# Hybrid decoder block on eight cores: where the low halves of the weights are subtracted and the head norms are squared

## The edit

Three things. `POOL_LO` and `DVE_LO` go, with one of the two semaphores: VectorE makes the low half of every piece, in the order of the list, and `wait_split` waits for the count n + 1. ScalarE makes the squares of the head norms with an activation (Square) instead of a product on GpSimd; the waits for `raw` and for the transposes of the job before go with it, and GpSimd keeps the `rms` part. And in the list `ssq` moves at some places: behind `kvout` for blocks 0 and 7, behind `turn` for blocks 1 and 6 (for block 1 also ahead of `rows` 3). GpSimd's product in `decay_rows` no longer waits for low halves.

```diff
-POOL_LO = [10, 13, 14, 16, 18, 20, 22, 24, 27, 29, 31, 34, 35, 38, 39, 41, 43, 47, 51, 57,
-           59, 63, 65, 67, 68, 71, 72, 75, 76, 78, 83, 87, 91, 95, 99, 102, 103, 107, 111, 115,
-           118, 119, 123, 127, 129, 131, 135, 136]
-DVE_LO = [n for n in range(len(PIECES)) if n not in POOL_LO]
...
-    tl += [("rows", 0), ("rows", 1), ("bias_prep",), ("x", 2), ("rows", 2), ("kv", 0, 5), ("kv", 0, 6), ("ssq", 0), ("kv", 0, 7), ("kvout", 0)]
+    tl += [("rows", 0), ("rows", 1), ("bias_prep",), ("x", 2), ("rows", 2), ("kv", 0, 5), ("kv", 0, 6), ("kv", 0, 7), ("kvout", 0), ("ssq", 0)]
...
-            beside[0], beside[2] = [("ssq", 1)], [("rows", 3), ("turn", "job", 0), ("x", 3)]
+            beside[0], beside[2] = [], [("turn", "job", 0), ("ssq", 1), ("rows", 3), ("x", 3)]
...
-            beside = {0: [("ssq", 6), ("rows", 8), ("turn", "job", 5)], 2: [("rows", 9)], 3: [("dup", 6)], 4: [SPLIT],
-                      5: [("aug_heads",), SPLIT], 6: [SPLIT, ("turn", "job", 6)], 7: [SPLIT, ("ssq", 7), ("kvout", 7)]}
+            beside = {0: [("turn", "job", 5), ("ssq", 6), ("rows", 8)], 2: [("rows", 9)], 3: [("dup", 6)], 4: [SPLIT],
+                      5: [("aug_heads",), SPLIT], 6: [SPLIT, ("turn", "job", 6)], 7: [SPLIT, ("kvout", 7), ("ssq", 7)]}
...
-            if n in POOL_LO:
-                eng.wait_ge(w_lo_pool, POOL_LO.index(n) + 1)
-            else:
-                eng.wait_ge(w_lo_dve, DVE_LO.index(n) + 1)
+            eng.wait_ge(w_lo_done, n + 1)
...
-                    elif what == "split" and a[0] in POOL_LO:
-                        n, = a
-                        lo_done += 1
-                        cut = slice(0, width(n))
-                        pool.wait_ge(w_hi_done, n + 1)
-                        hi, lo, landed = w(n, cut)
-                        gp.tensor_tensor(lo, landed, hi.bitcast(F32), ALU.subtract).then_inc(w_lo_pool, 1)
...
-                        pool.wait_ge(raw_done, job + 1)
-                        if job:
-                            pool.wait_ge(turned, last_unit("job", job - 1))
-                        gp.tensor_tensor(dup[:, 0:heads * hd], raw_of(job)[:, 0:heads * hd], raw_of(job)[:, 0:heads * hd],
-                                         ALU.mult).then_inc(head_squared, 1)
...
-                        pool.wait_ge(w_lo_pool, lo_done)
...
+                    elif what == "ssq":
+                        job, = a
+                        heads, hd, _ = job_shape(job)
+                        act.wait_ge(raw_done, job + 1)
+                        if job:
+                            act.wait_ge(turned, last_unit("job", job - 1))
+                        nc.scalar.activation(dup[:, 0:heads * hd], raw_of(job)[:, 0:heads * hd], ACT.Square).then_inc(head_squared, 1)
...
-                    elif what == "split" and a[0] not in POOL_LO:
+                    elif what == "split":
...
-                        tt(lo, landed, hi.bitcast(F32), ALU.subtract).then_inc(w_lo_dve, 1)
+                        tt(lo, landed, hi.bitcast(F32), ALU.subtract).then_inc(w_lo_done, 1)
```

More of the change, by code:

```diff
@@ L421, in block_program @@
         w_landed = [sem(f"w_landed{i}") for i in range(SLOTS + MORE)]
-        w_hi_done, w_lo_dve, w_lo_pool, w_used = sem("w_hi_done"), sem("w_lo_dve"), sem("w_lo_pool"), sem("w_used")
+        w_hi_done, w_lo_done, w_used = sem("w_hi_done"), sem("w_lo_done"), sem("w_used")
         kv_done, v_hi, v_lo, logit = sem("kv_done"), sem("v_hi"), sem("v_lo"), sem("logit")
@@ L940, in rms @@
                     gp.tensor_tensor(dst, dst, minus_half[:, 0:n], ALU.pow).then_inc(eps_sem, 1)
-                lo_done, stats_done = 0, 0
+                stats_done = 0
                 pool.wait_ge(vecs_landed, 16)
```

## What the kernel has to compute

```python
h = rmsnorm(x, g_mix)
proj = h @ w_in            # q, k, v of two branches, forget logits, memory queries, 3 gates
qa, ka = rmsnorm(qa, qn_swa), rmsnorm(ka, kn_swa)      # per head, over its 64 columns
qf, kf = rmsnorm(qf, qn_fox), rmsnorm(kf, kn_fox)
yf = forgetting_attention(qf, kf, vf, log_sigmoid(fl + b_forget)) @ w_o_fox
ya = swa_attention(qa, ka, va, sinks, rel_bias) @ w_o_swa
mk, mv = split(rmsnorm(mem, g_mem) @ w_mem_kv)
ym = memory_attention(rmsnorm(qm, qn_mem), rmsnorm(mk, kn_mem), mv) @ w_o_mem
x = x + (g0 * ya + g1 * yf + g2 * ym) @ w_out          # g: sigmoid gates
x = x + square(relu(rmsnorm(x, g_mlp) @ w_up)) @ w_down
```

## Where the time went without the edit

| | us |
|---|---|
| median of 3 runs | 448.97 |
| the runs | 444.33, 449.03, 448.97 |
| span of the profiled execution, slowest core (core 2) | 442.7 |
| spans of the eight cores | 427.7 to 442.7 |

### Profiler output for the unedited kernel

How to read it: one execution, slowest core, us unless ns; L and a number is a source line. 1 busy time by engine, 2 the same in 40 slices (tenths; PEclk the granted TensorE clock), 3 DMA queues, 4 the chain that set the end, 5 groups by cost and what they waited for, 6 DMA issues and landing times.

```text
span 442.7 us, 5340 instructions; the slowest of 8 cores (427.7 to 442.7 us)
## 1 busy us (share of the span) xinstructions
PE 385.1 (87%) x1990; PEld 328.4 (74%) x1990; DVE 324.0 (73%) x350; ACT 245.5 (55%) x358; POOL 223.0 (50%) x145
## 2 busy tenths in 40 slices
PE   5799999999859479997995798989579999898985
PEld 5799999999746358886894576767367777676863
DVE  1755655556788977577548756769786999999894
ACT  1654543336675716755649355574448869484750
POOL 2233438856758914455226322414556646658390
PEclk9899999999988959997998998979698999999999
DMA  7962731256994928984498542539796999999821
GB/s 150 296 229 97 182 110 58 81 190 168 290 305 151 279 58 250 251 256 143 107 278 234 143 142 63 177 110 254 260 290 207 325 325 331 347 305 321 313 80 47
DMA packets 32229, 90.78 MB, mean 205 GB/s; under 512 B 3459, under 2 KB 5548, under 8 KB 31948
## 3 DMA queue, kind: packets, MB, share of 16 engines
q1 hardware_dynamic: 32204, 90.44, 67.5%
HBM read 87.80 MB, written 2.11 MB: 203 GB/s over the span
## 4 chain that ended last, share of the span: by engine, by line
PE 46%; DVE 31%; issue 7%; ACT 6%; POOL 5%; DMA 4%; SPq 0%; POOLq 0%; ACTq 0%; DVEq 0%
DVE w_lo L1221 14%; PE psum L565 13%; PE psum L566 12%; PE psum L567 12%; DVE w_more_lo L1221 5%; DMA w_landed<-in_w_in 4%; PE psum L786 3%; ACT w_hi L1024 3%; DVE keys_decay L1324 1%; POOL head_rstd L940 1%; POOL dup L985 1%; PE psum L636 1%; POOL w_lo L977 1%; DVE dup L1264 1%; PE psum L634 1%
## 5 line engine op out<-in xcount | busy, mean ns | idle before, releaser
L977 POOL TENSOR_TENSOR w_lo<-w_landed,w_hi 128x1024 fp32r<-128x1024 f32 x40 | 109.4, 2743 | 93.6 <-ACT w_hi L1024 93.6
L1221 DVE TENSOR_TENSOR w_lo<-w_landed,w_hi 128x1024 fp32r<-128x1024 f32 (+1 forms) x74 | 126.2, 1728 | 13.2 <-ACT w_hi L1024 12.8
L1024 ACT ACTIVATE w_hi<-w_landed 128x1024 fp32r<-128x1024 f32 (+1 forms) x114 | 115.8, 1057 | 27.3 <-DMA w_landed<-in_w_in 16.2
L565 PE MATMUL psum<-w_hi,xt_own_hi 128*128 128x512 f32 (+3 forms) x104 | 42.7, 411 | 17.4 <-DVE w_lo L1221 14.5
L565 PE MATMUL psum<-w_hi,xt_slot_hi 128*128 128x384 f32 x168 | 54.7, 326 | 0.0
L566 PE MATMUL psum<-w_lo,xt_slot_hi 128*128 128x384 f32 x168 | 53.8, 320 | 0.0
L567 PE MATMUL psum<-w_hi,xt_slot_lo 128*128 128x384 f32 x168 | 53.7, 319 | 0.0
L566 PE MATMUL psum<-w_lo,xt_own_hi 128*128 128x512 f32 (+3 forms) x104 | 40.6, 391 | 0.0
L567 PE MATMUL psum<-w_hi,xt_own_lo 128*128 128x512 f32 (+3 forms) x104 | 40.6, 390 | 0.0
L565 PEld LDWEIGHTS psum<-w_hi,xt_own_hi 128*128 128x128 f32 x104 | 21.3, 205 | 22.3 <-DVE w_lo L1221 15.6
L977 POOL TENSOR_TENSOR w_more_lo<-w_more_landed,w_more_hi 128x1024 fp32r<-128x1024 f32 x8 | 24.3, 3038 | 17.2 <-ACT w_more_hi L1024 17.2
(11 more groups left out here) (261 smaller groups left out, 918.8 us busy)
## 6 DMA issues: line engine op xcount, KB each, us to landing
w_landed<-in_w_in SPq DMA_DIRECT2D x38, 512.0 KB, 5.3
w_landed<-in_w_mlp_up SPq DMA_DIRECT2D x20, 512.0 KB, 5.7
w_landed<-in_w_mlp_down SPq DMA_DIRECT2D x20, 512.0 KB, 6.5
w_more_landed<-in_w_mlp_up SPq DMA_DIRECT2D x12, 512.0 KB, 6.1
w_more_landed<-in_w_mlp_down SPq DMA_DIRECT2D x12, 512.0 KB, 6.4
w_landed<-in_w_in SPq DMA_DIRECT2D x8, 516.0 KB, 12.0
w_landed<-in_w_mem_kv SPq DMA_DIRECT2D x8, 512.0 KB, 10.8
w_landed<-in_w_out SPq DMA_DIRECT2D x8, 512.0 KB, 10.3
```

Of the source, the lines that this page charges most:

```text
L565: mm(out, a_hi, b_hi, start=first, stop=False)
L977: gp.tensor_tensor(lo, landed, hi.bitcast(F32), ALU.subtract).then_inc(w_lo_pool, 1)
L1024: copy = lambda out, src, **scale: nc.scalar.activation(out, src, ACT.Copy, **scale)
L1221: tt(lo, landed, hi.bitcast(F32), ALU.subtract).then_inc(w_lo_dve, 1)
```

## On the chip

Run time went down by 5.4%.

The changed kernel takes 422.59 us in the median of five runs (419.38 to 426.35), the kernel before on the same chip 445.07 (five runs, 444.08 to 449.03). The ratio is 0.946, with an interval of 0.942 to 0.950: faster by 5.4%, some 24 us. The ratio is that of the runs in which no die was slower at a lower granted clock; by the plain medians it is 0.950, or 22.5 us. The forecast was 424.0, with 414 to 438. The span of the slowest core went from 442.7 to 420.8 us.

The account below looks back on a forecast made before the run. TensorE was taken to wait for VectorE's low halves, stretched by GpSimd's subtractions. Gains 12 + 2 + 4.5 + 6.5 = 25 us, squares 0, from 448.97 gave 424; likeliest case 415 to 432, whole range 414 to 438.

Parts of the forecast that it names:

- The mechanism: Whole kernel: GpSimd subtractions stretch VectorE's instructions; without them a low half takes 1.22 us, VectorE's sum falls from 324.0 to about 316.
- The slower rival: Contention isn't GpSimd's: a subtraction beside full DMA traffic still takes 1.75 us; time 477 us, chance 0.06.
- 113 to 158: Query projections and forget gates: piece 23 reaches TensorE earlier, 9 us (bounds 5 and 12), plus 3 for the clock, sum 12.
- The 3 us of clock: Query stage: TensorE ran at granted clock 0.51 for 6.2 us behind the long wait; without that wait, 3 us gained.
- 158 to 238: Stage with TensorE 91% busy: the stretched dup ahead of the gate sums goes; gain 2 us, bounds -2 and 4.
- VectorE has gaps in each head's step, into which GpSimd's low halves fit: 158 to 238 us: VectorE's gaps of a microsecond and more per head's step take in this stretch's GpSimd low halves.
- 238 to 332: Less dup waiting, stretched L1353 and L1420, low halves before the residual, slightly better clock: gain 4.5 us, bounds 0 and 8.
- The 5.2 us without releaser: 238 to 332 us: a TensorE wait with no releaser shown, following a landing of w_out; it stays.
- MLP: 332 to 440 us: VectorE no longer late; DMA-limited part at most 4.5, tail 3.9; gain 6.5 us, bounds 2 and 9.
- The rival "DMA takes the place": DMA takes the wait's place: MLP gives 0, residual stretch 1.5 less, first stage 3 less; 435 us, chance 0.20.
- Squares: 0.: Fourteen squares moved from GpSimd to ScalarE: value 0 us, bounds -1.5 (shorter chain) and +8.8 (every square on the path).
- TensorE's waits for low halves: Sign over the whole kernel: the prediction is wrong if these waits stay above 15 us; they were 19.7 us.

Follow-up runs that it names:

- experiment 3: Changed kernel plus four GpSimd memsets of 128x512, to an unread tile, at each of the 48 former low-half places: 428.6 us, 0.955 by the medians.
- experiment 4: Changed kernel plus two GpSimd subtractions of 128x512, results unread, at each of the 48 former low-half places: 458.05 us, ratio 1.027.
- experiment 6: Changed kernel with two orders edited: job 7's dup ahead of the split beside it, J_KA's square behind J_QM's turn: 421.08 us, ratio 0.944.
- experiment 7: Kernel of experiment 6 with two of the MLP's prefetches issued later, behind w_out's first loads: 419.17 us, ratio 0.935.
- experiment 10: Kernel of experiment 7 with nine low halves of the heads stage back on GpSimd: 420.87 us, ratio 0.939.
- experiment 9: Repeat of only the squares moved to ScalarE with the new list order, low halves as before, beside the kernel before: 442.93 against 447.26 us, ratio 0.979.
- experiment 2: Only the squares moved to ScalarE with the new list order, 48 low halves kept on GpSimd as in the kernel before: 443.82 us, ratio 0.983.
- Experiment 1: Kernel before with only the low halves moved to VectorE, squares left on GpSimd: 425.54 us against 448.67, ratio 0.947.

## Review

### Why the prediction came out as it did

- **The mechanism** held: the means, VectorE's sum (309.3; about 316 had been predicted, 310 to 325, so it is just below), GpSimd's 70.9 for 75, `keys_decay` at 1.24 us. That GpSimd's reads are what stretches VectorE was argued then; experiments 3 and 4 show it. The slower rival is out: at 0.99 to 1.00 of DMA a subtraction still takes 1.22.
- **113 to 158: 12 predicted, 10.2 measured.** The 12 are 9, with bounds 5 and 12, and 3 for the clock. VectorE's chain from `dup` to the end of the low half takes 154.95 - 143.99 = 11.0 us, where 10.0 were worked out of 19.4. The wait before piece 23's product was to be gone or under 2 us and is 2.1 to 3.7 us on the eight cores, 3.0 in the mean; with the orders of experiments 6, 7 and 10 the mean is 2.5 to 2.7. That step was too hopeful. And the wait at job 7's `dup`, 2.24 in TensorE's timeline of before, grew to 4.22 (means 2.2 and 3.8), since the low half ahead of it in VectorE's queue waits for ScalarE's high half: up to 2 us that the prediction hadn't in its list. The 3 us of clock were put in this stage, but the stretch of 157.8 to 164 us runs past the first scores, which start at 160.5 on that core: more than half of it lies in the next stage.
- **158 to 238: 2 predicted, 1.0 measured, and not for the reason given.** The granted clock of this stage rose from 0.95 to 0.99 (means over the cores). At the same clock the stage became longer: the windows of this stage alone, core 6 before and core 5 after (columns as in the earlier trace rows), are

```profile
159.00:230.13 71.13, 65.69 (x414) 57.20 (x412) 51.50 (x68) 47.14 (x69) 34.15 (x18) 0.99 0.80 228
151.76:225.59 73.83, 66.26 (x412) 56.76 (x413) 59.59 (x79) 49.97 (x74) 10.06 (x7) 1.00 0.83 229
```

  Before, the two cores at 0.99 took 71.1 and 71.5 us; after, the six at 0.99 to 1.00 took 71.8 to 74.4, 73.1 in the mean. So the clock gave some 3 us and the rest of the stage took back some 2. The step "VectorE has gaps in each head's step, into which GpSimd's low halves fit" is the one that failed: with GpSimd's low halves kept and only the squares moved the stage gets shorter at the same clock (experiment 9), with all low halves on VectorE it gets longer. At its start four low halves delay the first row maximum, and TensorE waits for `probs` (1.3 us on seven cores, 2.8 on one). What holds the rest of the stage isn't settled: experiment 10 took load from VectorE and gained nothing. That the long wait ahead of the stage lets loads and low halves run ahead, so that removing it is partly given back later, would fit all rows, but no run tried it alone.
- **238 to 332: 4.5 predicted, 3.6 measured.** The 5.2 us without releaser were left as fixed behind a landing of `w_out`; on that core the wait stayed, as 4.2 us, and experiment 7 shows that most of it came from the order of the loads, which could be changed. J_KA's square did stand in front of the transposes as said. ScalarE, core 2:

```profile
237.28 0.42 ACT L1037 ACTIVATE dup<-raw 128x256 f32<-128x256 f32 x1 [6.58 <-PE psum L779]
...
239.50 0.67 ACT L1004 ACTIVATE qm<-psum,vecs 128x512 fp32r<-128x512 f32 x1
```

- **MLP: 6.5 predicted, 8.8 measured,** inside 2 to 9, but the split was wrong. The prediction named two parts, 4.5 us at most from DMA and 3.9 from the tail, and took 6.5. From the stage's first product to the landing of its last weight piece the cores take 89.3 us before and 89.8 after (means over the eight), so the loads gave nothing. From there to the end of the program they take 18.7 and 9.4: all of the gain lies behind the last landing. ScalarE's last high halves and VectorE's last low halves, before (core 2) and after (core 0):

```profile
423.12 3.90 ACT L1024 ACTIVATE w_more_hi<-w_more_landed 128x1024 fp32r<-128x1024 f32 x4
421.35 8.93 DVE L1221 TENSOR_TENSOR w_lo<-w_landed,w_hi 128x1024 fp32r<-128x1024 f32 x3
430.20 4.53 DVE L1221 TENSOR_TENSOR w_more_lo<-w_more_landed,w_more_hi 128x1024 fp32r<-128x1024 f32 x2
...
411.36 1.06 ACT L1004 ACTIVATE w_more_hi<-w_more_landed 128x1024 fp32r<-128x1024 f32 x1 [0.17 <-DMA w_more_landed<-in_w_mlp_down]
408.83 4.84 DVE L1208 TENSOR_TENSOR w_more_lo<-w_more_landed,w_more_hi 128x1024 fp32r<-128x1024 f32 x4
```

  Before, VectorE ended its last low half 7.7 us behind the last high half, with subtractions of 2.3 to 3.0 us beside GpSimd's; after, 1.3 us behind. So the contention cost the MLP nothing as long as the loads came in, and its whole price at the end, as a backlog. The rival "DMA takes the place" is right in that the loads gave nothing; its price of 6.5 is refuted, since the tail, which it counted as nothing too, gave 9.3.
- **Squares: 0.** Right for the squares on top of the moved low halves, not for the squares alone: these give 4.9 us by the medians of experiment 2 and 5.2 by those of its repetition. The bounds were 1.5 us of gain and 8.8 us of loss, so with GpSimd's low halves in place the gain is outside them. No table load was added: both profiles hold five, and the squares of J_KA and the first memory job run behind Sigmoid's table, with the next load, Exp's, only behind them. The Trainium skill (ScalarE: Activation LUTs, Table sets: the hidden batching unit) counts cheap functions as members of every set, and the trace agrees.
- **TensorE's waits for low halves** are 13.1 + 0.8 us, under the 15 named, but 5.3 of it stands at the start of the kernel. In the MLP they are small.

The sum, 25 against 22.8 by stages, is close because three terms were 1 to 2 us too high and one 2.3 too low. The time, 424 against 422.59, is closer still by luck: it was worked out from a median of 448.97, and the kernel before beside the changed one had 445.07. The time is inside by more than its steps deserve.

### What to carry to other kernels

Before sharing elementwise work between VectorE and GpSimd, compare the mean of a VectorE instruction with its median, and look at what GpSimd does while it is long: a 2.4 to 3.4 us GpSimd subtraction that stretches its neighbours by 2 us each is no help. Take the load off where one queue's order allows it, then look again: each wait removed shows the next one in order (`dup`, then `logf_r`; the low half, then the row maximum), and a wait that is put down to an engine can be the order of the loads behind it. When a stage has two resources near full share, as the MLP now has, relieving one gives only the distance to the other: a third less for TensorE gave 5 of 103 us. And before a gain or a loss of a stage is put down to a change, its granted clock has to be compared too.

### What the runs showed of the hardware

- GpSimd work that only writes (192 memsets of 0.53 us) leaves VectorE's two-input subtraction at 1.23 us; GpSimd work with two inputs (96 of 1.72 us) brings it to 1.47 and 1.76 in the mean. In the kernel before, an instruction of 64 elements (a tensor_scalar, with one input from SBUF) took 2.38 us instead of 0.21 and one of 1.22 took 3.4, beside GpSimd subtractions of 2.7 in the mean: what is added is some 2.2 us in both, near the length of GpSimd's instruction and not in proportion to VectorE's. GpSimd's subtraction beside the short one (core 2) was

```profile
119.10 2.43 POOL L977 TENSOR_TENSOR w_lo<-w_landed,w_hi 128x1024 fp32r<-128x1024 f32 x1
```

  and ended at 121.53; VectorE's, started at 119.21, ended at 121.59. That it is a block and not a slower rate is read from these rows; no run measured the two separately.
- TensorE's granted clock in the MLP was lower on chips B, C and D than on chip A, at nearly the same load. Experiment 1, chip B, core 2, the MLP window and two stretches of it:

```profile
320.00:400.00 80.00, 80.00 (x329) 66.73 (x328) 68.77 (x68) 57.69 (x67) 0.00 (x0) 0.84 0.99 320
344.50:349.50 5.00, 5.00 (x23) 4.07 (x22) 5.00 (x6) 5.00 (x7) 0.00 (x0) 1.00 1.03 360
350.00:396.00 46.00, 46.00 (x185) 38.52 (x184) 37.47 (x37) 30.90 (x36) 0.00 (x0) 0.81 1.01 326
```

  TensorE is busy for all 80 us. The clock was granted at 0.81 for most of the window and at 1.00 in between, with no idle TensorE before either change. 0.81 is neither of the two levels (1.2 and 2.4 GHz), the only ones that chip A's records hold. The kernel after had 1.00 on chip A with 79 of 80 busy (core 2), and 0.91 on chip C in the mean. The same kernel's MLP takes 99.2 us on A and 102.1 on C; that of experiment 1, which has the same instructions there, 104.1 on B. The kernel before loses less, 108.0 us on A and 109.1 on D at 0.95. Versions of this kernel can be compared on one chip only, and the faster the rest becomes, the more of the time hangs on this.
